# Up: weights loaded ahead of the wait for block sums, and a third product bank

## The chip, the cores and the metric

The kernel runs on one core of one Trainium2 chip. The metric is the device time of one execution in microseconds, median of the runs.

## What is computed

One layer of an encoder on 2048 tokens of width 1024, float32: a combined projection, two kinds of attention, an output projection, a squared-ReLU MLP, a gate, a norm. The change is in the MLP:

```python
hn = rms_norm(h, g_mlp[i])
h = h + jnp.square(jax.nn.relu(hn @ w_up[i])) @ w_down[i]      # w_up 1024 x 4096, w_down 4096 x 1024
```

## The kernel before, in words

The whole layer is one program; its stages follow one another without a barrier, and each engine has its list of instructions in an order written out by hand, with waits on semaphores. `Mix` (attention merge, output projection) hands over to `Up` (hn @ w_up and the squared ReLU), `Up` to `Down` (the product with w_down), `Down` to `Gate`.

**Products.** Matrices are float32, and the matmul takes them in two parts, hi (ACT makes it by a rounding copy) and lo (DVE makes it as the difference). `matmul3` (L136 to L138) is hi*hi, hi*lo, lo*hi.

**Up** (class from L1712 on) has 32 steps: 16 blocks of 256 columns of w_up (`FB` = 16), for the first and then for the second half of the tokens. A step is a 2x2 block product by Strassen's scheme in Winograd's form: 7 products of sums of blocks instead of 8. A product is 4 chunks x 3 matmuls = 12 matmuls of 128x512, a step 84. In one step n:

- `load_a` (L1757 to L1764): SP waits until the sums and splits of step n-1 no longer read the one raw buffer `a` (the last of them is s4, semaphore `a_made`), then issues two DMAs of 512 KB at L1762.
- `sum_a` (L1766): POOL makes three sums of weight blocks (L1769, L1771, L1772). `sum_s4` (L1774): DVE makes the fourth (L1779).
- `hi_a` (L1792, ACT) and `lo_a` (L1798, DVE) split the seven left operands. Each has one buffer, freed by the product of the step before that read it.
- `product(n, q)`, q = 0 to 6, on PE. Products 0, 2, 4 and 6 go to bank `a`, 1 and 3 to bank `c`, 5 to `acc_b`. Banks `a` and `c` are the two of `acc` and change places from step to step. Products 2, 4, 6 and 3 add to what their bank holds.
- Between them ACT copies the partial results out of the banks (`copy`, L2030) and DVE adds them to others (`add`, L2113). That gives u21, u22, u11; u12 is what bank `a` holds after product 6. `y` is a ReLU in place (L2038) and a square (L2034). `relu` (L2047) is the ReLU that reads bank `a` after product 6.
- `sum_s` (L1899 to L1913): POOL makes the four block sums of the results that Down wants, for each half j of the columns, after the squares of u11 and u12.
- SP stores with `store_2` (L1949: u21 and u22 as they are) and `store_1` (L1954, L1956, L1959: with the block sums).

What sets the order. ACT in step n: copy of product 0 (`p1`), split 6 of this step, copy of product 1, copy of product 2, then for the next step split 0, ReLU and square of u21, splits 1 and 2, u22, splits 3 and 4, u11, split 5, then `relu` of this step and its square. PE: product 1 of step n+1 waits for the `relu` of step n (`out` at 7 per step), since it starts anew in the bank that this reads; product 0 waits for the `add` of product 3. Product 2 waits for the copy of product 0, product 3 for that of product 1. SP, in step n: `load_a(n + 1)`, the stores left over from step n-1 (`store_1` of half 1), in some steps loads and stores for the sums of w_down (`T_STEPS`: steps 2 to 8 and 18 to 26, sums on DVE at L1886 to L1891), `store_2` of both halves, `store_1` of half 0. POOL: `sum_a(n + 1)`, `sum_s` of both halves. DVE begins no addition into a result buffer before the stores of the step before have read it.

In step 15 the activations of the second half are split as well (`switch`; `hi_b` L1850 on ACT, `lo_b` L1858 on DVE, sums L1808, L1815, L1820, L1825, all 128x2048), spread between the pieces above.

**Down** begins in the same banks: its first product (of s = 0) writes Up's bank 0 of `acc`, product 1 bank 1, product 5 the bank behind `acc_b`; `wait_added` and `wait_last` stand for Up's last readers.

Of the kernel before, what the change touches and what calls it, by code (L numbers as in the profile page):

```python
# [41 lines left out]
ACT = mybir.ActivationFunctionType  # L42
# [1669 lines left out]
class Up:  # L1712
# [3 lines left out]
    STEPS, HALVES, HT = 2 * D_FF // 256, 2, TILES // 2  # L1716
# [3 lines left out]
    def __init__(self, kit, fixed, mix):  # L1720
        self.nc, self.D, self.fixed, self.mix = kit.nc, kit.dram, fixed, mix
        quarter, part = [P, KC // 2, 512], [P, KC // 2, P]
        self.xt = place(kit, "e_xt", 0, [P, 2, KC, 512])
        homes = [32, 48, 124.25, 140.25, 156.25, 172.25, 96]
        self.b_hi = [place(kit, f"e_b_hi{q}", kb, quarter, F32R) for q, kb in enumerate(homes)]
        self.b_lo = [place(kit, f"e_b_lo{q}", kb + 8, quarter, F32R) for q, kb in enumerate(homes)]
        self.b_raw = [place(kit, f"e_b_raw{q}", kb + 8, quarter) for q, kb in enumerate(homes)]
        self.a = place(kit, "e_a", 68, [P, KC // 2, 6, P])
        homes = [188.5, 192.5, 196.5, 80, 84, 88, 92]
        self.a_hi = [place(kit, f"e_a_hi{q}", kb, part, F32R) for q, kb in enumerate(homes)]  # L1730
        self.a_lo = [place(kit, f"e_a_lo{q}", kb + 2, part, F32R) for q, kb in enumerate(homes)]
        self.s4 = place(kit, "e_s4", homes[6] + 2, part)
        self.p1, self.p7, self.u2 = (place(kit, "e_" + n, kb, [P, 512]) for n, kb in (("p1", 120), ("p7", 122), ("u2", 64)))
        self.u21, self.u22, self.u11, self.u12 = (
            place(kit, f"e_u{n}", 112 + 2 * k, [P, 512]) for k, n in enumerate(("21", "22", "11", "12")))
        self.s2 = [place(kit, f"e_s2_{j}", 66 + j, [P, 2, P]) for j in range(2)]
        self.stored_1, self.stored_2, self.stored_s = (kit.sem_pair("e_stored_" + n) for n in ("1", "2", "s"))
        self.t = [place(kit, f"e_t{k}", 14 * k, [P, 7, 512]) for k in range(2)]
        self.t_in, self.t_sum = kit.sem_pair("e_t_in"), kit.sem_pair("e_t_sum")
        with ExitStack() as mem:  # L1740
            ps = lambda name, n: mem.enter_context(kit.nc.psum_tensor("e_" + name, [P, n, 512], F32))
            ps("low", 2)
            self.acc = ps("acc", 2)
            self.acc_b = ps("acc_b", 1)
        names = "xt_in a_in prod out add a_hi a_made a_sum b_sum b_t1 b_hi b_lo b_lop y s_sum t_stored"
        self.S = {name: kit.sem("e_" + name) for name in names.split()}

    POS = (0, 1, 5, 3, 4, 2)

    def half(self, k, j):  # L1750
        return self.xt[:, j, 4 * k:4 * k + 4]
# [172 lines left out]
    def wait_last(self, eng):  # L1924
        eng.wait_ge(self.S["out"], 7 * self.STEPS)

    def wait_stored(self, eng):
        for j in range(2):
            eng.wait_ge(self.stored_1[j], 16 * self.STEPS)
            eng.wait_ge(self.stored_2[j], 32 * self.STEPS)  # L1930
            eng.wait_ge(self.stored_s[j], 16 * self.STEPS)
# [4 lines left out]
    def program(self, block, down):  # L1936
# [5 lines left out]
        def _(sp):  # L1942
# [9 lines left out]
            def store_1(n, j, u1, u2):  # L1952
# [6 lines left out]
                sp.dma_start(pairs(n, j, 0, 2), u1[:].rearrange("p (i k t) -> p i k t", i=2, k=2)  # L1959
                             ).then_inc(self.stored_1[j], 16)  # L1960

            for n in range(STEPS - 1):
                self.load_a(sp, n + 1)
                if n == 0:
                    mix.store_xt(sp, TILES - 1)
                if n:
                    store_1(n - 1, 1, self.u12, self.u22)
                if n == FB + 2:
                    self.wait_xt_used(sp, 1)
                if n in T_STEPS:  # L1970
                    m = T_STEPS.index(n)
                    if m >= 2:
                        sp.wait_ge(S["t_stored"], 32 * (m - 1))
                    if m == 0:
                        self.wait_xt_used(sp, 0)
                    self.load_t(sp, m)
                if n == T_STEPS[-1] + 2:
                    self.wait_t(sp)
                    down.load_w(sp, 0, 0)
                    for t in range(4):  # L1980
                        down.load_h(sp, 0, t)
                if n - 1 in T_STEPS:
                    self.store_t(sp, T_STEPS.index(n - 1))
                if n in range(10, 14):
                    if n == 10:
                        sp.wait_ge(S["t_stored"], 32 * T_STEPS.index(FB + 2))
                        for t in range(HT, TILES):
                            mix.wait_xt(sp, t)
                    for t in (2 * (n - 10), 2 * (n - 10) + 1):
                        self.load_xt(sp, 1, t)  # L1990
                store_2(n, 0, self.u21, 1)
                store_2(n, 1, self.u22, 2)
                store_1(n, 0, self.u11, self.u21)
            n = STEPS - 1
            self.wait_parts(sp)
# [29 lines left out]
        def _(act):  # L2025
# [15 lines left out]
            def relu(n):  # L2041
                act.wait_ge(S["prod"], Q * n + Q)
                if n:
                    act.wait_ge(self.stored_1[1], 16 * n)
                else:
                    mix.wait_xt(act, TILES - 1)
                nc.scalar.activation(self.u12[:], self.acc[:, n % 2], ACT.Relu).then_inc(S["out"], 1)  # L2047
                square(n, 4, self.u12)

            for n in range(STEPS):  # L2050
                a, c = self.acc[:, n % 2], self.acc[:, 1 - n % 2]
                switch = n + 1 == FB
                if n == 0:
                    mix.wait_products(act, TILES - 1)
# [52 lines left out]
        def _(dve):  # L2107
# [5 lines left out]
                nc.vector.tensor_tensor(out[:], acc, part[:], ALU.add).then_inc(S["add"], 1)  # L2113

            for n in range(STEPS):
                a, c = self.acc[:, n % 2], self.acc[:, 1 - n % 2]
                switch = n + 1 == FB
                if n == 0:
                    mix.h_out(dve, TILES - 2)
# [75 lines left out]
        def _(pe):  # L2195
            def product(n, q):
                z = n // FB
                out = (self.acc[:, n % 2], self.acc[:, 1 - n % 2], self.acc[:, n % 2], self.acc[:, 1 - n % 2],
                       self.acc[:, n % 2], self.acc_b[:, 0], self.acc[:, n % 2])[q]
                pe.wait_ge(S["a_made"], 8 * n + (q + 1 if q < 6 else 8))  # L2200
                if n % FB == 0:
                    self.wait_b(pe, z, q)
                if q == 0 and n:
                    pe.wait_ge(S["add"], 3 * (n - 1) + 1)
                if q == 1 and n:
                    pe.wait_ge(S["out"], 7 * (n - 1) + 7)
                if q == 2:
                    pe.wait_ge(S["out"], 7 * n + 1)
                if q == 3:
# [22 lines left out]
class Down:  # L2232
# [109 lines left out]
    def program(self, block, gate):  # L2342
# [87 lines left out]
        def _(pe):  # L2430
            def product(k, q, s):
                c, a, b = self.acc[s]
                if k % 2:
                    c, a = a, c
# [4 lines left out]
                if q == 0:  # L2439
                    if k:  # L2440
                        self.wait_sums(pe, k - 1, 3, s)
                    elif s:
                        up.wait_added(pe, 3)
                    else:
                        up.wait_added(pe, 1)
                if q == 1:
                    if k:
                        self.wait_sums(pe, k - 1, 6, s)
# [1 line left out]
                        up.wait_last(pe)  # L2450
                if q in (2, 3, 4):
                    self.wait_sums(pe, k, q - 2, s)
                if q == 5 and k:
                    self.wait_sums(pe, k - 1, 5, s)
                if q == 6:
                    self.wait_sums(pe, k, 4, s)
                for j in range(J):
# [414 lines left out]
```

## Time and profile before

| | us |
|---|---|
| median of 3 runs | 3198.47 |
| lowest, highest run | 3195.52, 3200.28 |
| profiled execution: span from first to last instruction | 3196.2 |
| profiled execution: time of its own beside the span | none is given |
| PE busy | 3116.5 |
| DVE, ACT, POOL busy | 1809.0, 1553.6, 1357.8 |
| Up, first matmul to first matmul of Down | 1678.2 to about 2323.7 |

A profile shows one execution. PE, DVE, ACT, POOL are the engines, PEld the weight loads of PE, SPq the issuing of DMAs by SP. Times are us from the first instruction; L with a number is the line of the kernel. A matmul's shown duration (0.39 us) overlaps that of the next; what counts is the distance of their starts. In brackets behind an instruction stands how long its engine stood idle before it, and what ended that. Tiles of Up begin with e_: e_a weights, e_b activations, e_acc and e_acc_b the banks, e_u results; h_ is Down, d_ is Mix.

### The profile page before, as it was taken

How to read it: one execution, taken by the hardware profiler on the slowest of the kernel's cores; microseconds unless marked ns; L12 is line 12 of the kernel's file. 1: busy time of each engine (PE TensorE's matmuls, PEld its weight loads, DVE VectorE, ACT ScalarE, POOL GpSimd, SP SyncE). 2: the span in 40 equal slices, each digit the busy share in tenths (PEclk: the TensorE clock that was granted, in tenths of full speed). 3: DMA queues.
4: the chain of work that ended last, by engine and by line, in shares of the span. 5: the costliest groups of instructions: out<-in, count | busy, mean ns of one | idle time of the engine just before them, and what ended most of it. 6: DMA issues, size and time to landing. Idle time of an engine off the chain costs nothing.

```text
span 3196.2 us, 48937 instructions
## 1 busy us (share of the span) xinstructions
PE 3116.5 (98%) x17504; PEld 2695.4 (84%) x17504; DVE 1809.0 (57%) x3106; ACT 1553.6 (49%) x2824; POOL 1357.8 (42%) x1113
## 2 busy tenths in 40 slices
PE   8999999999999999998999999899999999999998
PEld 8988889788888999997887888787778888887887
DVE  5134343898989966665556666666445545552222
ACT  4011110687888878884235555555553334333332
POOL 2123331011111146771245666666576656665222
PEclk9999999999999999999999999999999999999999
DMA  5234336303031348756754775477696678665221
GB/s 168 99 102 131 119 109 177 88 22 87 22 88 31 81 103 198 166 146 192 239 172 158 253 235 172 148 252 249 201 289 197 198 242 259 197 189 194 75 75 56
DMA packets 467407, 493.43 MB, mean 154 GB/s; under 512 B 84064, under 2 KB 377312, under 8 KB 461920
## 3 DMA queue, kind: packets, MB, share of 16 engines
q1 hardware_dynamic: 463824, 484.02, 49.6%
q10 hardware_dynamic: 3344, 6.29, 0.8%
q8 instruction: 142, 2.33, 0.3%
q14 instruction: 97, 0.79, 0.1%
HBM read 322.05 MB, written 168.17 MB: 153 GB/s over the span
## 4 chain that ended last, share of the span: by engine, by line
PE 80%; DMA 6%; POOL 5%; ACT 4%; issue 2%; DVE 1%; SPq 1%; POOLq 0%; ACTq 0%; DVEq 0%
PE c_pv L844 6%; PE h_acc L136 6%; PE h_acc L137 6%; PE h_acc L138 6%; PE a_acc L136 6%; PE a_acc L137 6%; PE a_acc L138 6%; PE b_pv L984 4%; PE c_scores L825 3%; PE c_scores L826 3%; PE c_turned L833 3%; PE b_scores L1236 3%; DMA e_a<-w_up_dram 3%; PE b_turned L1246 2%; PE f_gate_acc L136 2%
## 5 line engine op out<-in xcount | busy, mean ns | idle before, releaser
L2312 POOL TENSOR_TENSOR h_u_lo<-h_u_raw,h_u_hi 128x512 fp32r<-128x512 f32 x224 | 380.2, 1723 | 205.0 <-ACT h_u_hi L2308 204.8
L136 PE MATMUL h_acc<-h_w_hi,h_u_hi 128*128 128x512 f32 x896 | 349.9, 391 | 4.0 <-POOL h_u_lo L2312 2.6
L137 PE MATMUL h_acc<-h_w_lo,h_u_hi 128*128 128x512 f32 x896 | 349.5, 390 | 0.0
L138 PE MATMUL h_acc<-h_w_hi,h_u_lo 128*128 128x512 f32 x896 | 349.3, 390 | 0.0
L741 DVE TENSOR_REDUCE c_neg_half<-c_scores 128x1 f32<-128x1024 f32 x256 | 312.7, 1222 | 44.5 <-PE c_scores L826 44.4
L136 PE MATMUL e_acc<-e_b_hi,e_a_hi 128*128 128x512 f32 x768 | 303.3, 395 | 22.4 <-ACT e_u L2047 17.4
L2402 DVE TENSOR_TENSOR h_h<-h_acc,h_h 128x512 f32<-128x512 f32 x224 | 153.6, 689 | 300.3 <-PE h_acc L138 300.3
L698 ACT ACTIVATE c_e<-c_scores,c_neg_max 128x1024 f32<-128x1024 f32 x256 | 286.3, 1119 | 68.1 <-DVE c_neg_max L748 68.1
L138 PE MATMUL e_acc<-e_b_hi,e_a_lo 128*128 128x512 f32 x768 | 300.7, 392 | 0.0
L137 PE MATMUL e_acc<-e_b_lo,e_a_hi 128*128 128x512 f32 x768 | 300.6, 391 | 0.0
L844 PE MATMUL c_pv<-c_v,c_at 128*128 128x128 f32 x2048 | 270.3, 275 | 0.4 <-ACT c_o L712 0.4
L844 PEld LDWEIGHTS c_pv<-c_v,c_at 128*128 128x128 f32 x2048 | 248.6, 192 | 0.7 <-ACT c_o L712 0.5
L2308 ACT CAST h_u_hi<-h_u_raw 128x512 fp32r<-128x512 f32 x224 | 127.5, 617 | 228.6 <-DMA h_u_raw<-s_u 228.5
L665 POOL TENSOR_SCALAR c_mean<-c_ssq,c_eps 128x1 f32<-128x1 f32 x64 | 18.5, 289 | 506.1 <-ACT c_o_junk L719 476.3
L825 PE MATMUL c_scores<-c_kt_hi,c_qs 128*128 128x512 f32 x512 | 225.3, 440 | 7.6 <-ACT c_e L698 7.5
L1798 DVE TENSOR_TENSOR e_a_lo<-e_a,e_a_hi 128x512 fp32r<-128x512 f32 x192 | 166.3, 881 | 111.2 <-ACT e_a_hi L1792 106.5
L826 PE MATMUL c_scores<-c_kt_lo,c_qs 128*128 128x512 f32 x512 | 204.7, 400 | 0.0
L331 ACT ACTIVATE a_hl<-a_prod 128x512 fp32r<-128x512 f32 x64 | 40.5, 633 | 335.3 <-POOL a_prod L458 335.3
L136 PEld LDWEIGHTS h_acc<-h_w_hi,h_u_hi 128*128 128x128 f32 x896 | 168.5, 188 | 40.2 <-POOL h_u_lo L2312 5.2
L137 PE MATMUL a_acc<-a_xt_lo,a_w_hi 128*128 128x512 f32 x512 | 199.3, 389 | 0.0
L136 PE MATMUL a_acc<-a_xt_hi,a_w_hi 128*128 128x512 f32 x512 | 199.3, 389 | 0.0
L138 PE MATMUL a_acc<-a_xt_hi,a_w_lo 128*128 128x512 f32 x512 | 199.3, 389 | 0.0
(204 smaller groups left out, 7867.6 us busy)
## 6 DMA issues: line engine op xcount, KB each, us to landing
h_u_raw<-s_u SPq DMA_DIRECT2D x224, 256.0 KB, 3.5
s_u<-e_u SPq DMA_DIRECT2D x192, 256.0 KB, 3.2
s_qkt<-a_hl SPq DMA_DIRECT2D x128, 256.0 KB, 2.8
e_a<-w_up_dram SPq DMA_DIRECT2D x64, 512.0 KB, 4.7
h_w_raw<-s_t SPq DMA_DIRECT2D x32, 1024.0 KB, 7.9
h_w_raw<-w_down_dram SPq DMA_DIRECT2D x24, 1024.0 KB, 7.8
b_kt<-s_qkt SPq DMA_DIRECT2D x64, 256.0 KB, 9.5
e_t<-w_down_dram SPq DMA_DIRECT2D x32, 512.0 KB, 6.0
```

What stands on the lines that cost most here:

```text
L136: nc.tensor.matmul(out, lhs_hi, rhs_hi, start=first, stop=False, skip_group_check=onto)
L137: nc.tensor.matmul(out, lhs_hi, rhs_lo, start=False, stop=False, skip_group_check=onto)
L138: return nc.tensor.matmul(out, lhs_lo, rhs_hi, start=False, stop=last, skip_group_check=onto)
L698: nc.scalar.activation(e[:, n % 2, m, f * HALF:(f + 1) * HALF], bank(n, u), ACT.Exp, bias=neg_max[:, n % 2, m:m + 1], accum_out=sums[:, n ...
L741: nc.vector.tensor_reduce(neg_half[:, m, f:f + 1], bank(n, u), AX.X, ALU.max, negate=True).then_inc(S["halved"], 1)
L825: nc.tensor.matmul(found, queries, kt_hi[h % 2][:, m, cols], start=True, stop=False)
L826: ins = nc.tensor.matmul(found, queries, kt_lo[h % 2][:, m, cols], start=False, stop=True)
L844: ins = nc.tensor.matmul(pv[:, :VD], at[:, s, c], v[h % 2][:, c], start=(c == 0), stop=(c == KT - 1))
L984: ins = nc.tensor.matmul(pv[:, w % 2, s * W1:(s + 1) * W1], et[:, w % 2, s * chunks + c], v[:, BASE[p] + r * CHUNKS[p] + j + c, side:side ...
L1798: self.nc.vector.tensor_tensor(self.a_lo[q][:], raw, self.a_hi[q][:].bitcast(F32), ALU.subtract).then_inc(S["a_made"], 1)
L2312: self.nc.gpsimd.tensor_tensor(self.u_lo[q][s][:], self.u_raw[q][s][:], self.u_hi[q][s][:].bitcast(F32), ALU.subtract).then_inc(self.S["u_ ...
L2402: nc.vector.tensor_tensor(tile, bank[:], tile, ALU.add).then_inc(S["h"], 1)
```

## The change

The load of a step's weights is issued one place earlier in SP's list: load n+2 stands in step n behind `store_2` and in front of `store_1` of half 0; before it stood behind that, at the head of step n+1. Its own wait is the same. `acc` is now a tuple of three banks: `a` of step n is bank n % 3, `c` is bank (n + 1) % 3, so that step n+1 has the `c` of step n as its `a` and a bank as its `c` that step n does not use. Product 1 of step n waits for the `relu` of step n-2. Down's first products wait for other events of Up's end, as Up's last step leaves other banks.

```diff
             ps("low", 2)
-            self.acc = ps("acc", 2)
+            first = ps("acc", 2)
             self.acc_b = ps("acc_b", 1)
+            third = ps("acc_c", 1)
+            self.acc = (first[:, 0], first[:, 1], third[:, 0])
...
+    def banks(self, n):
+        return self.acc[n % 3], self.acc[(n + 1) % 3]
...
+    def wait_before_last(self, eng):
+        eng.wait_ge(self.S["out"], 7 * (self.STEPS - 1))
...
+            self.load_a(sp, 1)
             for n in range(STEPS - 1):
-                self.load_a(sp, n + 1)
                 if n == 0:
                     mix.store_xt(sp, TILES - 1)
...
                 store_2(n, 0, self.u21, 1)
                 store_2(n, 1, self.u22, 2)
+                if n + 2 < STEPS:
+                    self.load_a(sp, n + 2)
                 store_1(n, 0, self.u11, self.u21)
...
-                nc.scalar.activation(self.u12[:], self.acc[:, n % 2], ACT.Relu).then_inc(S["out"], 1)
+                nc.scalar.activation(self.u12[:], self.banks(n)[0], ACT.Relu).then_inc(S["out"], 1)
...
-                a, c = self.acc[:, n % 2], self.acc[:, 1 - n % 2]
+                a, c = self.banks(n)
...
-                out = (self.acc[:, n % 2], self.acc[:, 1 - n % 2], self.acc[:, n % 2], self.acc[:, 1 - n % 2],
-                       self.acc[:, n % 2], self.acc_b[:, 0], self.acc[:, n % 2])[q]
+                a, c = self.banks(n)
+                out = (a, c, a, c, a, self.acc_b[:, 0], a)[q]
...
-                if q == 1 and n:
-                    pe.wait_ge(S["out"], 7 * (n - 1) + 7)
+                if q == 1 and n >= 2:
+                    pe.wait_ge(S["out"], 7 * (n - 2) + 7)
...
-                        up.wait_added(pe, 1)
+                        up.wait_before_last(pe)
...
-                if q == 5 and k:
-                    self.wait_sums(pe, k - 1, 5, s)
+                if q == 5:
+                    if k:
+                        self.wait_sums(pe, k - 1, 5, s)
+                    elif s == 0:
+                        up.wait_added(pe, 1)
```

## Rows read from the trace of the kernel before

**Rows 1.** The page: busy time of PE, share of the span, instructions

```profile
PE 3116.5 (98%) x17504; PEld 2695.4 (84%) x17504; DVE 1809.0 (57%) x3106; ACT 1553.6 (49%) x2824; POOL 1357.8 (42%) x1113
```

**Rows 2.** Table of stretches: length, busy us (instructions) of each engine, granted clock, DMA share, GB/s

```profile
1702.30:1726.40 24.10, 20.81 (x85) 16.81 (x86) 12.74 (x15) 13.66 (x26) 12.08 (x12) 0.93 0.41 131
...
1726.40:1821.60 95.20, 95.20 (x422) 78.86 (x421) 61.70 (x70) 50.10 (x87) 60.42 (x55) 1.00 0.74 240
...
1821.60:1900.60 79.00, 77.21 (x337) 62.76 (x336) 51.43 (x58) 42.29 (x76) 48.19 (x44) 1.00 0.72 238
...
1995.80:2028.30 32.50, 22.87 (x86) 17.78 (x85) 27.30 (x20) 21.31 (x28) 18.70 (x12) 0.84 0.28 89
...
2028.30:2124.10 95.80, 95.68 (x421) 78.66 (x420) 60.46 (x67) 51.46 (x91) 59.67 (x55) 1.00 0.68 221
...
2124.10:2304.70 180.60, 174.34 (x758) 141.10 (x758) 111.10 (x126) 94.86 (x165) 107.75 (x99) 1.00 0.70 230
```

**Rows 3.** Groups of instructions, steps 1 to 31 of Up: busy, mean ns, idle before

```profile
L136 PE MATMUL e_acc<-e_b_hi,e_a_hi 128*128 128x512 f32 x744 | 293.7, 395 | 21.2 <-ACT e_u L2047 17.4 <-ACT e_p L2030 2.9 <-DVE e_u L2113 0.6
```

**Rows 4.** Timeline of PE: start, duration, instruction, idle time before and its releaser

```profile
1708.56 0.76 PE L136 MATMUL e_acc<-e_b_hi,e_a_hi 128*128 128x512 f32 x1 [3.29 <-ACT e_u L2047]
...
2005.42 0.77 PE L136 MATMUL e_acc<-e_b_hi,e_a_hi 128*128 128x512 f32 x1 [6.71 <-ACT e_u L2047]
...
2011.96 0.77 PE L136 MATMUL e_acc<-e_b_hi,e_a_hi 128*128 128x512 f32 x1 [2.15 <-ACT e_p L2030]
...
2203.39 0.39 PE L136 MATMUL e_acc<-e_b_hi,e_a_hi 128*128 128x512 f32 x1
...
2207.24 0.47 PE L136 MATMUL e_acc<-e_b_hi,e_a_hi 128*128 128x512 f32 x1 [0.97 <-ACT e_u L2047]
```

**Rows 5.** Timelines of ACT, DVE, SP's queue and POOL, steps 25 and 26

```profile
2197.77 1.29 POOL L1769 TENSOR_TENSOR e_a<-e_a 128x512 f32<-128x512 f32 x1 [2.28 <-DMA e_a<-w_up_dram]
...
2206.51 0.59 ACT L2047 ACTIVATE e_u<-e_acc 128x512 f32<-128x512 f32 x1
...
2207.24 1.23 DVE L1779 TENSOR_TENSOR e_s<-e_a 128x512 f32<-128x512 f32 x1
...
2210.24 0.36 SPq L1954 DMA_DIRECT2D s_u<-e_u  x1
...
2211.79 1.10 SPq L1762 DMA_DIRECT2D e_a<-w_up_dram  x2
...
2217.43 0.62 ACT L1792 CAST e_a_hi<-e_a 128x512 fp32r<-128x512 f32 x1 [3.85 <-DMA e_a<-w_up_dram]
...
2217.47 1.30 POOL L1769 TENSOR_TENSOR e_a<-e_a 128x512 f32<-128x512 f32 x1 [1.97 <-DMA e_a<-w_up_dram]
...
2226.21 0.59 ACT L2047 ACTIVATE e_u<-e_acc 128x512 f32<-128x512 f32 x1
```

**Rows 6.** Timelines of ACT, SP's queue and DVE, steps 1, 15 and 16

```profile
1708.99 0.57 ACT L2030 COPY e_p<-e_acc 128x512 f32<-128x512 f32 x1
...
2007.73 0.36 SPq L1954 DMA_DIRECT2D s_u<-e_u  x1
...
2011.24 0.57 ACT L2030 COPY e_p<-e_acc 128x512 f32<-128x512 f32 x1
...
2014.79 1.22 DVE L1779 TENSOR_TENSOR e_s<-e_a 128x512 f32<-128x512 f32 x1
...
2020.31 0.69 DVE L2113 TENSOR_TENSOR e_u<-e_acc,e_u 128x512 f32<-128x512 f32 x1 [0.73 <-PE e_acc L138]
```

**Rows 7.** SP's line L1954, 64 stores: from issue to landing

```profile
DMA to landing us min/median/max: 2.1/2.4/5.5
```

**Rows 8.** Timelines of DVE and POOL, step 14: two that meet

```profile
1962.84 2.82 DVE L1808 TENSOR_TENSOR e_xt<-e_xt 128x2048 f32<-128x2048 f32 x1
...
1963.59 2.66 POOL L1910 TENSOR_TENSOR e_s<-e_u,e_u 128x256 f32<-128x256 f32 x1
```

**Rows 9.** SP's line L1949, 64 stores: from issue to landing

```profile
DMA to landing us min/median/max: 2.1/3.6/9.5
```

More of the change, by code:

```diff
@@ L2115, in _ @@
             for n in range(STEPS):
-                a, c = self.acc[:, n % 2], self.acc[:, 1 - n % 2]
+                a, c = self.banks(n)
                 switch = n + 1 == FB
@@ L2197, in product @@
                 z = n // FB
-                out = (self.acc[:, n % 2], self.acc[:, 1 - n % 2], self.acc[:, n % 2], self.acc[:, 1 - n % 2],
-                       self.acc[:, n % 2], self.acc_b[:, 0], self.acc[:, n % 2])[q]
+                a, c = self.banks(n)
+                out = (a, c, a, c, a, self.acc_b[:, 0], a)[q]
                 pe.wait_ge(S["a_made"], 8 * n + (q + 1 if q < 6 else 8))
```

## The prediction

> **What bounds the kernel now.** Read the page first: PE is busy for 98% of the span [rows 1]. What can be won on a share like that is little, and it has to be time in which PE stands still. A table of stretches then shows where it does. The stretches are cut at the first matmul of a step of Up. Five steps from 1726.4 on (5 x 84 = 420 matmuls) take 95.20 us with PE busy in all of it: 0.2267 us a matmul, 2.72 us a product of 12, 19.04 us a step. Four steps from 1821.6 on take 79.00 instead of 76.16, nine from 2124.1 on take 180.60 instead of 171.36, five from 2028.3 on take 95.80 instead of 95.20. Step 1 takes 24.10 instead of 19.04, step 16 takes 32.50 instead of 19.04 [rows 2]. The groups of instructions say on whom PE waits: of its 21.2 us of idle time ahead of the first matmul of a product, 17.4 end with the relu, ACT L2047 [rows 3]. The timeline of PE puts each of these waits at the same place, product 1 of a step; rows for steps 1, 16 and 26 stand for 15, and one shows where step 26 begins [rows 4].
>
> The wait is plain in the code: product 1 of step n+1 writes the bank that the relu of step n reads. It can be met as long as the relu ends within the 2.72 us of product 0. The timeline of step 26 shows why it isn't [rows 5]. The step begins at 2203.39, product 1 could follow 2.72 later, at 2206.1, and begins at 2207.24 [rows 4]. Product 6 of step 25 ended at about 2203.6 (0.2 for its last matmul), yet the relu begins at 2206.51: ACT works in order, and stands behind the splits of the weights of step 26. Those come late from the load: s4 of step 26 ends at 2208.47, which is all that the load for step 27 needs, but SP issues it at 2211.79, since the store of L1954 ahead of it waits for POOL's block sums until 2210.24, and two more stores follow. It lands at 2217.4, where ACT had waited 3.85 us and POOL 1.97 us. So there is a loop (load, sums and splits of the weights, squares, block sums on POOL, SP's store, next load), and in the steps that lose time it takes 19.6 to 20.3 us, more than PE's 19.04: two passes of POOL's L1769 lie 19.70 apart [rows 5].
>
> **Part 1, the load in front of the block sums.** No instruction is added or dropped. Two DMAs of 512 KB are issued once s4 is made. The gain at the source is 2211.79 - 2208.47 = 3.3 us per step of this kind, and the loop is cut: load, sums and splits up to s4 remain. From the load's landing (2217.4) to the relu (2226.21) it is 8.8 us, from the relu to the end of s4 2.0 (2206.51 to 2208.47), from there to landing 5.6 (2211.79 to 2217.4): 16.4 us, less than 19.04 [rows 5]. POOL's own loop is next: of the 19.70 us between two L1769, 1.97 are the wait for this DMA, so 17.7 are work and order; of the 31 passes, one of which stands here, none but the switch's has more than 18.0. Slack 1.0 us. Both loops shorter than PE's, the relu begins when product 6 is done, and product 1 of the next step doesn't wait. This part alone takes away the waits of steps 7 to 10 and 21 to 30, also a late product 6 in step 29, where DVE stood behind the same late weights: 2.84 + 9.24 + the greater part of 0.60.
>
> What SP moves it past: store_1(n,0), four waits and three DMAs, now stands behind the wait for s4. In a normal step s4 is ready before the sums (2208.47 against 2210.24), so it costs nothing; the DMAs' issue takes 1.1 us and fits in that gap. In step 15, where the second half's activations are split, s4 ends only at 2016.0, and the store that went out at 2007.73 will go out at about 2017.1, behind 1 MB. Its waiter is DVE's addition at 2020.31 [rows 6], and a store of this line lands in 2.1 to 5.5 us, median 2.4 [rows 7]: late by 0 to 2.3 us. That addition has cover: product 6, which needs the one after it, begins at 2025.6 (one product before the end of the step at 2028.3). I take 0, and keep 0 to 2 us as bound.
>
> **Part 2, the third bank.** Product 1 now waits for the relu of two steps ago, long done. In steps 7 to 10 and 21 to 30 it finds nothing left to take; it is the second cover over the same wait. It counts where the relu is late for another reason.
> Step 1: product 1 could begin at 1705.1 (its step at 1702.3) and begins at 1708.56 [rows 4]; the mean granted clock of the step is 0.93 [rows 2], which is 3.4 us at 1.2 instead of 2.4 GHz, or 1.5 us lost. Wait and slow clock make up the 5.1 us. With the change it begins at 1705.1 and product 2 follows once ACT has copied product 0. That copy is behind the late relu and its square in ACT's order, at 1708.99 for 0.57 [rows 6]: product 2 at 1709.7 instead of 1712.8 (1708.56 + 2.72 + 1.5 of slow clock), and the step ends 3.0 us earlier. This supposes that PE, idle for 1.7 us there, keeps its clock. With the same fall it would be 1.5. In step 16 the clock fell after an idle time of 2.15 us [rows 2, 4]; 1.7 is less, and I take 3.0, bound 1.5. The Trainium skill ("TensorE: Matmul & The Clock Gate", "What's actually happening") says that the clock is throttled by default and that activity releases it; by that alone the dip could come here too, and the sum would be 14.2 instead of 15.7.
> Step 16: product 1 would begin at 1998.6 instead of 2005.42, but product 2 still waits for the copy at 2011.24, which ACT makes after three splits of activations of 128x2048, and product 3 for the copy after s4 [rows 4, 6]. Neither moves. The 6.7 us wait turns into a longer one one product later: 0. If POOL gets ahead a little in step 15, up to 1 us may come of it.
> Step 17: its rest of the 0.60.
> Down's first products wait for other events of the last step than before, all long past or the same; 0, with 1 us to either side for its start, where ACT waits for loads.
>
> **The sum.** 2.84 + 0.60 + 9.24 = 12.7 (steps 7 to 10, 17 to 21, 22 to 30), and 3.0 in step 1: 15.7 us. Nothing behind Up gives it back: PE is the bound of Down and the gate. Of the profiled execution the span alone is shown, 3196.2 us; it lies within the runs (3195.52 to 3200.28) and 2.3 under their median, 3198.47. Against the span: 3180.5; carried over to the median: 3182.8.
>
> **A rule that speaks against it.** POOL's L1910 takes 2.66 us beside a DVE instruction of 2.82 us, elsewhere 1.07 or 0.74 [rows 8]. The Trainium skill, "SBUF — State Buffer", "Who interferes with whom", says that a DVE instruction with two SBUF inputs and a GpSimd one that reads SBUF share a port, and the later one is blocked for the whole of the other. The trace agrees. The change moves POOL's work against DVE's, so these meetings will fall differently; the rival below has what that may cost.
>
> **Rivals.** (A) POOL becomes the pace. For: slack is but 1.0 us a step. If in the 16 steps with sums of w_down on DVE POOL meets it more often, by four sums at 1.07 instead of 0.74 (1.3 us) up to one at 2.66 instead of 1.07 (1.6 us) [rows 8], 0.3 to 0.6 a step are lost behind the slack: 0.45 x 16 = 7.2, time 3190.0. Against: the sums of w_down already run beside POOL in the 18.0. Chance 0.08.
> (B) The load doesn't get faster, because its wait for s4 becomes the late one, or DMA time is what counts. Then only the bank works: it lets the relu be later by 1.6 us (one product more, 2.72, less square and copy, 1.15), once for each run of late steps, as the loop stays at 19.7: 1.6 x 2 + 0.4 + 3.0 = 6.5, time 3192.0. Against: the four numbers from rows 5. Chance 0.07.
> (C) Slower. The stores of a step now queue behind 1 MB of load. Counted from the start of product 6 of step n, the store leaves at 6.3 us (additions, squares, three sums); the addition of product 3 that waits for it has to begin by 16.3, so that it, a split and the next addition (0.69 + 1.23 + 0.69) end before product 6 of the next step, at 19.04. That leaves 10 us to land. L1954 took at most 5.5 [rows 7], but L1949 in the same queue up to 9.5 [rows 9]. If it were 9.5 and 2.8 more for the load's bytes, each of 16 steps with heavy traffic would lose 2.3: 37 - 15.7 = 21 slower, 3219.6. From 1.4 us per such step on it is a loss. Chance 0.04.
> (D) More than forecast: step 16 and the start of Down gain 1 to 3 us, 3180. Chance 0.06. Forecast: 0.75.
>
> **Range and chances.** 0.2% (6.4 us) is about what a measurement of this kernel can tell from no change. The forecast with its bounds (1.5 less in step 1, 2 for the switch, 1 for Down, 1.5 for the runs' scatter) covers 3179 to 3187; A and B reach to 3192; C is left out, and the edge of B. Range 3178.5 to 3191.5. Faster: forecast, D, A and a third of B, less what I don't know of: 0.87; same 0.08; slower 0.05.
>
> **What would show it.** In the profile after: PE's waits for ACT L2047 gone from e_acc, stretches of steps 2 to 15 and 17 to 31 at 19.04 each; L1762 issued within 0.1 us after L1779 ends in each step; POOL's waits for this DMA, 1.97 us in step 26, cut to nothing or nearly; a wait for the copy L2030 of 1.5 us in step 1 and of about 10 in step 16; Up over by 2289. Wrong would be: steps of 19.5 with PE waiting for L2030 or for a_lo (A or B), or DVE waiting for s_u (C).

## The result, and the profile after

The changed kernel takes **3182.65 us** (median of 4 runs, 3178.32 to 3183.42), the kernel before on the same chip 3199.38 (4 runs, 3195.52 to 3200.53). The ratio is 0.9947, with a 95% interval of 0.9933 to 0.9961: 16.7 us faster. The forecast was 3182.8, the range 3178.5 to 3191.5. The profiled execution after took 3183.42 us with a span of 3181.6, so 1.8 us lie around the span. All accounts below are of spans: 3196.2 before, 3181.6 after, 14.6 less.

The page of after gives the busy times, and then what stood still. PE kept its share of 98% of a shorter span [rows 1]:

```profile
PE 3111.3 (98%) x17504; PEld 2696.2 (85%) x17504; DVE 1777.9 (56%) x3106; ACT 1558.7 (49%) x2824; POOL 1349.4 (42%) x1113
```

The table of stretches of after, cut at the first matmul of steps 0, 1, 2, 15, 16, 17 and 31 (length, busy us and instructions of PE, PEld, DVE, ACT and POOL, granted clock, DMA share, GB/s), answers to [rows 2]:

```profile
1678.50:1704.20 25.70, 22.34 (x95) 17.70 (x93) 17.33 (x18) 14.59 (x18) 13.54 (x6) 0.93 0.31 113
...
1704.20:1725.40 21.20, 19.44 (x84) 15.80 (x85) 11.84 (x14) 12.81 (x24) 12.29 (x12) 1.00 0.44 137
1725.40:1972.90 247.50, 247.50 (x1093) 204.96 (x1092) 142.44 (x174) 137.42 (x238) 153.10 (x144) 1.00 0.71 230
1972.90:1992.60 19.70, 19.38 (x86) 15.72 (x85) 16.45 (x11) 11.80 (x16) 16.85 (x11) 1.00 0.42 134
1992.60:2025.70 33.10, 23.64 (x86) 18.37 (x85) 27.41 (x22) 20.16 (x29) 19.19 (x11) 0.79 0.29 94
2025.70:2292.20 266.50, 266.50 (x1177) 220.70 (x1176) 158.73 (x192) 149.08 (x255) 164.19 (x155) 1.00 0.71 235
```

Steps 2 to 14 take 247.5 us, 13 x 19.04, with PE busy in all of it; steps 17 to 30 take 266.5, 14 x 19.04. That is the floor that the prediction worked with, and all of the 12.7 us that lay above it is gone. Step 1 takes 21.2 instead of 24.1 at a granted clock of 1.00 instead of 0.93. Three stretches went the other way: step 0 (25.7; 24.1 before), step 15 (19.6; 19.0) and step 16 (33.1; 32.4).

The groups of instructions of after, steps 1 to 31, show where PE still waits in Up; the third bank is a tile of its own, e_acc_c [rows 3]:

```profile
L136 PE MATMUL e_acc<-e_b_hi,e_a_hi 128*128 128x512 f32 x496 | 194.6, 392 | 9.6 <-ACT e_p L2040 9.1 <-DVE e_u L2123 0.3 <-DVE e_a_lo L1803 0.2
...
L136 PE MATMUL e_acc_c<-e_b_hi,e_a_hi 128*128 128x512 f32 x248 | 97.0, 391 | 2.1 <-ACT e_p L2040 2.1
```

The 17.4 us of waits for the relu are gone. What is left are waits for ACT's copies: 1.73 in step 1, 7.37 and 2.10 in step 16. The timeline of PE has them; product 1, where the relu held it before, is not among them [rows 4]:

```profile
1711.70 0.47 PE L136 MATMUL e_acc<-e_b_hi,e_a_hi 128*128 128x512 f32 x1 [1.73 <-ACT e_p L2040]
...
1989.74 0.47 PE L136 MATMUL e_acc<-e_b_hi,e_a_hi 128*128 128x512 f32 x1 [0.32 <-DVE e_u L2123]
2005.53 0.77 PE L136 MATMUL e_acc<-e_b_hi,e_a_hi 128*128 128x512 f32 x1 [7.37 <-ACT e_p L2040]
2013.08 0.47 PE L136 MATMUL e_acc_c<-e_b_hi,e_a_hi 128*128 128x512 f32 x1 [2.10 <-ACT e_p L2040]
```

The timelines of SP's queue, DVE, ACT and POOL of after, around the end of step 25 and in step 26, answer to [rows 5]:

```profile
2197.23 0.60 ACT L2057 ACTIVATE e_u<-e_acc 128x512 f32<-128x512 f32 x1 [0.19 <-PE e_acc L138]
...
2197.69 1.23 DVE L1784 TENSOR_TENSOR e_s<-e_a 128x512 f32<-128x512 f32 x1
...
2198.95 0.92 SPq L1767 DMA_DIRECT2D e_a<-w_up_dram  x2
2200.69 0.37 SPq L1962 DMA_DIRECT2D s_u<-e_u  x1
...
2205.90 1.28 POOL L1774 TENSOR_TENSOR e_a<-e_a 128x512 f32<-128x512 f32 x1
...
2208.84 0.63 ACT L2048 ACTIVATE e_u<-e_u 128x512 f32<-128x512 f32 x1 [2.34 <-DVE e_u L2123]
```

The load goes out 0.03 us after s4 has ended (2197.69 + 1.23), 3.3 before, and the store behind it; the same 0.03 us stand ahead of all the loads from step 1 on. POOL's first sum doesn't wait for the DMA (1.97 before). The relu waits for PE's last matmul of the step and for nothing else (ACT idle for 0.19 us), and ACT now stands idle for additions, which PE itself paces. The list of waits over Up (us in total, times, longest) says the same: ACT's and POOL's for the load, 96.0 and 73.8 us before, are 8.3 and 17.1.

```profile
ACT e_u L2048 <- DVE e_u L2123: 92.8, 84, 5.5
...
POOL e_a L1774 <- DMA e_a<-w_up_dram: 17.1, 11, 6.5
...
ACT e_a_hi L1797 <- DMA e_a<-w_up_dram: 8.3, 4, 4.3
```

The account of the 14.6 us, span against span:

| stretch | change, us | forecast |
|---|---|---|
| start of Up | +0.3 | 0 |
| step 0 | +1.65 | 0 |
| step 1 | -2.9 | -3.0 |
| steps 7 to 10, 17, 21 to 30 | -12.7 | -12.7 |
| step 15 | +0.6 | 0 |
| step 16 | +0.7 | 0 |
| last step of Up and Down | -2.2 | 0 ± 1 |

### The profile page after: what moved, and what is told of

Its sections match the earlier page's. It is cut to its first block, busy times and chain, and to the rows that moved or that the text cites. A ratio compares the mean times of both kernels' runs of the same rounds, so it can differ in the third digit from the quotient of the medians.

```text
span 3181.6 us, 48936 instructions
## 1 busy us (share of the span) xinstructions
PE 3111.3 (98%) x17504; PEld 2696.2 (85%) x17504; DVE 1777.9 (56%) x3106; ACT 1558.7 (49%) x2824; POOL 1349.4 (42%) x1113
## 4 chain that ended last, share of the span: by engine, by line
PE 92%; POOL 2%; DVE 2%; issue 1%; DMA 1%; ACT 1%; SPq 0%; POOLq 0%; DVEq 0%; ACTq 0%
PE c_pv L844 7%; PE h_acc L136 6%; PE h_acc L137 6%; PE h_acc L138 6%; PE a_acc L138 6%; PE a_acc L136 6%; PE a_acc L137 6%; PE b_pv L984 4%; PE c_scores L825 4%; PE c_scores L826 3%; PE e_acc L136 3%; PE e_acc L137 3%; PE e_acc L138 3%; PE c_turned L833 3%; PE b_scores L1236 3%; PE b_turned L1246 2%
## 5 line engine op out<-in xcount | busy, mean ns | idle before, releaser
L136 PE MATMUL e_acc<-e_b_hi,e_a_hi 128*128 128x512 f32 x520 | 204.7, 394 | 10.7 <-ACT e_p L2040 9.1
L137 PE MATMUL e_acc<-e_b_lo,e_a_hi 128*128 128x512 f32 x520 | 203.8, 392 | 0.0
L138 PE MATMUL e_acc<-e_b_hi,e_a_lo 128*128 128x512 f32 x520 | 203.6, 392 | 0.0
L138 PEld LDWEIGHTS h_acc<-h_w_hi,h_u_lo 128*128 128x128 f32 x896 | 168.6, 188 | 35.1
```

The costliest lines, as they stand in the source:

```text
L136: nc.tensor.matmul(out, lhs_hi, rhs_hi, start=first, stop=False, skip_group_check=onto)
L137: nc.tensor.matmul(out, lhs_hi, rhs_lo, start=False, stop=False, skip_group_check=onto)
L138: return nc.tensor.matmul(out, lhs_lo, rhs_hi, start=False, stop=last, skip_group_check=onto)
```

## The experiments

The forecast rests on three claims: the load alone takes the waits of the ordinary steps, the bank alone takes only part of them, and the store held back at the switch is covered. Each was run by itself.

**The load alone.** The kernel before, with only SP's order changed and two banks:

```
+            self.load_a(sp, 1)
             for n in range(STEPS - 1):
-                self.load_a(sp, n + 1)
...
                 store_2(n, 1, self.u22, 2)
+                if n + 2 < STEPS:
+                    self.load_a(sp, n + 2)
                 store_1(n, 0, self.u11, self.u21)
```

> The kernel before with the load moved, and its two banks. Theory (the late relu is the end of a loop through the load; the bank is a second cover): the waits for the relu L2047 go in steps 7 to 10 and 21 to 30, each such step is back at 19.04 us, and only step 1 (24.1) and step 17 (0.3 over) keep theirs: about 12.3 us less in Up and up to 2 in Down's start, 3199.4 - 13.3 = 3186. Rival (the bank does it, and the load isn't what is late): waits at product 1 stay, time above 3195.

Measured: 3184.47 us (5 runs) against 3201.57, ratio 0.9949 (0.9935 to 0.9962). Its table of stretches (steps 1, 2 to 14, 16, 17 to 30):

```profile
1705.80:1730.15 24.35, 21.03 (x84) 16.97 (x85) 12.00 (x15) 14.81 (x27) 12.22 (x13) 0.93 0.40 130
1730.15:1977.67 247.52, 247.52 (x1093) 204.96 (x1092) 139.84 (x172) 135.29 (x235) 152.53 (x144) 1.00 0.71 229
...
1997.30:2031.60 34.30, 25.52 (x86) 19.75 (x85) 27.16 (x22) 21.30 (x30) 19.64 (x12) 0.80 0.28 92
2031.60:2298.10 266.50, 266.50 (x1177) 220.70 (x1176) 161.88 (x191) 147.39 (x254) 163.97 (x155) 1.00 0.72 235
```

All 27 ordinary steps are at the floor with two banks. Step 1 keeps its wait for the relu (3.30 us, next row) and its clock of 0.93, and so its 24.3 us: the 3 us of that step are what the bank brings. That is a reading of the traces. The times don't show it: 3184.47 without the bank, 3180.69 to 3182.65 with it, and the intervals of the ratios (0.9935 to 0.9962 without, 0.9933 to 0.9961 with it) are nearly the same. The 3186 that were expected lie within this interval too.

```profile
1712.13 0.47 PE L136 MATMUL e_acc<-e_b_hi,e_a_hi 128*128 128x512 f32 x1 [3.30 <-ACT e_u L2049]
```

**The bank alone.** The changed kernel with `load_a` put back at the head of the loop:

```
-            self.load_a(sp, 1)
             for n in range(STEPS - 1):
+                self.load_a(sp, n + 1)
...
-                if n + 2 < STEPS:
-                    self.load_a(sp, n + 2)
                 store_1(n, 0, self.u11, self.u21)
```

> The changed kernel with the load back behind store_1, three banks kept. Theory: ACT's times are those of the old loop (19.6 to 20.3 us a step in steps 7 to 10 and 21 to 30), and the third bank only lets PE run about 1.6 us further ahead of it, once per run of late steps. What step 1 gains is taken back by step 8, since ACT's loop hasn't moved. Waits now at product 2, for the copy. 3 to 5 us less than before: 3194.4 to 3196.4. Rival (the bank alone is enough): 3183, steps at 19.04.

Measured: 3206.00 us (11 runs) against 3201.57, ratio 1.0012 (1.0003 to 1.0021). This expectation failed, and its sign with it: alone, the bank doesn't gain; by this interval it loses a little, 0.1%, with 0.2% at the upper end. The relu waits are gone, and others are there. The groups of PE:

```profile
L136 PE MATMUL e_acc<-e_b_hi,e_a_hi 128*128 128x512 f32 x492 | 193.8, 394 | 20.3 <-ACT e_p L2038 13.5 <-DVE e_u L2121 6.6 <-DVE e_a_lo L1803 0.2
...
L136 PE MATMUL e_acc_c<-e_b_hi,e_a_hi 128*128 128x512 f32 x248 | 98.6, 398 | 8.9 <-DVE e_u L2121 8.8 <-ACT e_p L2038 0.2
```

The new waits are for an addition of DVE, 15.4 us in all, ahead of product 6, which goes on in the bank that this addition, that of product 4, has to read first. The timeline of SP's queue, ACT, DVE and PE in step 8, where the wait is longest:

```profile
1853.57 1.20 SPq L1767 DMA_DIRECT2D e_a<-w_up_dram  x2
...
1857.81 2.03 SPq L1885 DMA_DIRECT2D e_t<-w_down_dram  x2
...
1861.34 0.62 ACT L1797 CAST e_a_hi<-e_a 128x512 fp32r<-128x512 f32 x1 [8.01 <-DMA e_a<-w_up_dram]
...
1861.99 1.21 DVE L1803 TENSOR_TENSOR e_a_lo<-e_a,e_a_hi 128x512 fp32r<-128x512 f32 x1 [5.83 <-ACT e_a_hi L1797]
...
1863.12 0.68 DVE L2121 TENSOR_TENSOR e_u<-e_acc_c,e_p 128x512 f32<-128x512 f32 x1
...
1863.95 0.56 PE L136 MATMUL e_acc_c<-e_b_hi,e_a_hi 128*128 128x512 f32 x1 [3.08 <-DVE e_u L2121]
```

Read it from the bottom. PE waits for the addition of product 4; DVE, in order, has the first split of the next step's weights ahead of it; that waits for ACT's split, and ACT for the load, which is issued late as before and lands 7.8 us after its issue (5.6 in step 26 of the kernel before). PE got ahead of its weights by the third bank and met the same late load at another instruction. The steps 8, 23 and 27, with waits of 3.08, 2.95 and 2.97 us, take 23.8 to 24.0 us, and the granted clock of the stretch around step 8 falls:

```profile
1847.00:1871.30 24.30, 21.22 (x87) 17.07 (x86) 14.30 (x17) 12.08 (x23) 13.07 (x12) 0.93 0.67 218
```

Against the floor the 28 steps from 2 to 30 without step 16 lose 22.6 us here (589.5 us to the start of step 31, less 33.8 for step 16 and 533.1 for the 28), and 12.7 in the kernel before. Steps 8, 23 and 27 have 14.5 of the 22.6: 9.0 in the three waits, the rest at the lower clock behind them and in shorter delays.

**The bank alone, and DVE's order mended.** If the place of the split on DVE were the cause, the addition put ahead of it would bring the bank's gain back:

```
                 add(n, 3, self.u21, c, self.u2, 3, self.stored_2[0], 32)
-                if n + 1 < STEPS and n:
-                    self.lo_a(dve, n + 1, 0)
                 add(n, 4, self.u22, a, self.p7, 2, self.stored_2[1], 32)
...
-                    for q in range(int(n > 0), 3):
+                    for q in range(3):
                         self.lo_a(dve, n + 1, q)
```

> bank_only with DVE's second addition of a step in front of its split of the late weights, in every step. Theory (bank_only lost because PE ran ahead, and product 6 then waited for an addition that stands in DVE's list behind the split of weights not landed): the waits of product 6 on DVE go; what is left are ACT's copies, behind the late relu. 3 to 5 us less than the kernel before, some 8 less than bank_only. Rival (the bank itself, or its collisions, cost time): no better than bank_only.

Measured: 3205.82 us (11 runs) against 3201.03, ratio 1.0015 (1.0006 to 1.0024). The 3 us waits are gone, and the time is the same, so the gain that was expected of it failed too. Two rows of PE, from steps 27 and 28 of this kernel, show where it went:

```profile
2242.86 0.47 PE L136 MATMUL e_acc<-e_b_hi,e_a_hi 128*128 128x512 f32 x1 [0.73 <-DVE e_u L2121]
...
2252.09 0.47 PE L136 MATMUL e_acc<-e_b_hi,e_a_hi 128*128 128x512 f32 x1 [0.79 <-ACT e_p L2038]
```

In steps 21 to 30 nearly each step has a wait of this size, for a copy at product 2, an addition at product 6, or both, and takes 19.2 to 21.6 us; the 28 steps lose 19.7 us against the floor, at a granted clock of 1.00 in all of them. Whichever instruction PE meets, the loop through the late load still sets the pace, and neither the bank nor DVE's order did what the load's place does. Why this loop is even a little longer than before isn't shown. One part of it can be read: over the loads of steps 5 to 11 and 21 to 30, from the first issue to the landing of both DMAs, the mean is 5.7 us before, 6.2 in the bank alone and 5.9 here.

**A dose of the suspected wait.** In the changed kernel the load goes behind the stores of both halves:

```
                 if n:
                     store_1(n - 1, 1, self.u12, self.u22)
+                    self.load_a(sp, n + 1)
...
-                if n + 2 < STEPS:
-                    self.load_a(sp, n + 2)
                 store_1(n, 0, self.u11, self.u21)
```

> The changed kernel with the load one place later than in the kernel before, behind the block-sum stores of both halves. Theory (the loop sets the step wherever it is longer than PE's 19.04): the load leaves about 4.5 us later than at the old place, so a step takes about 24 us where w_down is summed (16 steps) and 22 to 23 elsewhere (14): about 130 us over the changed kernel, 3290 to 3330. Rival (the load's time is mostly hidden and the relu late for another reason): under 3230.

Measured: 3315.95 us (2 runs), ratio 1.0362 (1.0343 to 1.0381), as forecast. The load now waits for POOL's sums of both halves. Up to 2350 us (step 27), PE waits 52.1 + 30.3 us for DVE's additions ahead of product 6, and 10.7 more for copies (PE's groups):

```profile
L136 PE MATMUL e_acc<-e_b_hi,e_a_hi 128*128 128x512 f32 x427 | 177.1, 415 | 62.8 <-DVE e_u L2122 52.1 <-ACT e_p L2039 10.7
...
L136 PE MATMUL e_acc_c<-e_b_hi,e_a_hi 128*128 128x512 f32 x216 | 90.8, 420 | 30.3 <-DVE e_u L2122 30.3
```

The 28 steps from 2 to 30 without step 16 take 23.8 us on average, where 22 to 24 were expected, and lose 132 us against the floor. The idle time of PE ahead of its products is 88 of these; nearly all of the rest is the lower clock behind the waits (17 of the 28 stretches have a granted clock of 0.87 to 0.94).

With three banks the load in front of the sums, behind the first half's and behind both gives ratios of 0.9947, 1.0012 and 1.0362. That is the lever of this change.

**The store held at the switch.** In step 15 alone, `store_1` ahead of the load:

```
-                if n + 2 < STEPS:
+                if n + 2 < STEPS and n != FB - 1:
                     self.load_a(sp, n + 2)
                 store_1(n, 0, self.u11, self.u21)
+                if n == FB - 1:
+                    self.load_a(sp, n + 2)
```

> The changed kernel, but in step 15 alone the load of step 17's weights stands behind the store as before. Theory: the wait of DVE for the store ahead of step 16's addition of product 3 (3.16 us in the changed kernel's trace) goes, but product 6 had cover: time within 1 us of 3182.7. Rival (the held store is what makes steps 15 and 16 1.3 us longer than before): 1 to 2 us less.

Measured: 3182.35 us (5 runs), ratio 0.9937 (0.9922 to 0.9952), no difference that can be told, as expected. The changed kernel's rows of SP and DVE at the switch show what is covered:

```profile
2011.83 0.92 SPq L1767 DMA_DIRECT2D e_a<-w_up_dram  x2
2012.80 0.51 SPq L1962 DMA_DIRECT2D s_u<-e_u  x1
```

```profile
2018.54 0.69 DVE L2123 TENSOR_TENSOR e_u<-e_acc_c,e_u 128x512 f32<-128x512 f32 x1 [3.16 <-DMA s_u<-e_u]
...
2020.43 0.69 DVE L2123 TENSOR_TENSOR e_u<-e_acc,e_p 128x512 f32<-128x512 f32 x1 [0.60 <-PE e_acc L138]
```

The addition is released by the store, but the 3.16 us are not the store's. DVE is idle from 2015.4, product 3, which it has to wait for as well, has its last matmul at 2016.83 and ends at about 2017.4, and the store lands at 2018.4: the store holds DVE for about 1 us. With the store ahead of the load the same idle time stands there, and its releaser is PE:

```profile
2018.92 0.69 DVE L2125 TENSOR_TENSOR e_u<-e_acc_c,e_u 128x512 f32<-128x512 f32 x1 [3.20 <-PE e_acc_c L138]
```

So the half of the expectation on DVE failed: the wait doesn't go, since product 3 ends as late there. In the changed kernel's second profile it is 3.20 us for PE too. The next addition, which product 6 needs, waits only for PE (last row of the changed kernel). That the switch costs nothing therefore has two reasons: the cover that the prediction named, and a product 3 that is nearly as late as the store.

**The waits of step 16.** The longest idle time that is left is PE's wait for the copy in step 16. ACT's copies of products 0 to 2 were put between the last splits of the activations and ahead of the split of s4, and DVE's addition of product 4 ahead of a split:

```
                 if switch:
-                    for q in range(4, Q):
-                        self.hi_b(act, 1, q)
+                    a, c = self.banks(FB)
+                    copy(FB, 0, self.p1, a, 3)
+                    self.hi_b(act, 1, 4)
+                    copy(FB, 1, self.p7, c, 2)
+                    self.hi_b(act, 1, 5)
+                    self.hi_b(act, 1, 6)
...
-                if n + 1 < STEPS and n:
+                if n + 1 < STEPS and n and n != FB:
                     self.lo_a(dve, n + 1, 0)
...
-                    for q in range(int(n > 0), 3):
+                    for q in range(int(n > 0 and n != FB), 3):
                         self.lo_a(dve, n + 1, q)
```

> The changed kernel, with ACT's copies of products 0, 1 and 2 of step 16 put between the splits of the last three activation parts, instead of behind them and behind s4's split, and DVE's second addition of step 16 in front of its split of the late weights. Theory: PE's 7.4 and 2.1 us of waits in step 16 are order on ACT, not work: product 2 begins at about 2000 instead of 2005.5, product 6 at 2016 to 2018 instead of 2023: 5 to 7 us less, 3176 to 3178. Rival (DVE's splits of the activations bound step 16 in any order): 0 to 2 us less.

Measured: 3183.28 us (5 runs), ratio 0.9943 (0.9930 to 0.9956): nothing gained, where 5 to 7 us were expected. Its PE and DVE in step 16:

```profile
1999.54 0.47 PE L136 MATMUL e_acc<-e_b_hi,e_a_hi 128*128 128x512 f32 x1 [1.95 <-ACT e_p L2040]
...
2020.39 0.77 PE L136 MATMUL e_acc<-e_b_hi,e_a_hi 128*128 128x512 f32 x1 [7.19 <-DVE e_u L2131]
```

```profile
2017.77 0.69 DVE L2131 TENSOR_TENSOR e_u<-e_acc_c,e_u 128x512 f32<-128x512 f32 x1 [2.93 <-DMA s_u<-e_u]
...
2019.55 0.69 DVE L2131 TENSOR_TENSOR e_u<-e_acc,e_p 128x512 f32<-128x512 f32 x1 [1.08 <-DMA s_u<-e_u]
```

The wait for the copy fell from 7.37 to 1.95 and came back as 7.19 four products later: DVE is the late one there, with its splits of 128x2048 and with two stores behind the load: the one of half 0 that the change holds back (2.93 us), whose cover is now gone, and the one of half 1 (1.08), which stands behind this load in the kernel before too. So the last two edits belong together, and both were run in one kernel, beside the changed kernel once more, unedited:

> switch_copies_first with the load of step 17's weights behind the store in step 15. Theory (with the copies first, what held product 6 of step 16 for 7.2 us was DVE's addition, and that waited 2.93 and 1.08 us for the held store, queued behind 1 MB): the addition starts at about 2015 instead of 2017.8, product 6 at 2017 to 2018 instead of 2020.4, and its clock doesn't fall: 3 to 5 us less than the changed kernel, 3178 to 3180. Rival (DVE's splits alone hold it): within 1 us of the changed kernel.

> The changed kernel once more, unedited, beside the three below on the same chip: 3182.7 within 1.5 us, 16 to 18 us under the kernel before.

Measured: 3180.78 us (ratio 0.9942, 0.9929 to 0.9956) with both edits, 3180.69 us (0.9940, 0.9927 to 0.9952) unedited, 5 runs each. The stretches of step 16, first with both edits, then unedited:

```profile
1993.50:2024.10 30.60, 22.81 (x86) 17.71 (x85) 25.67 (x20) 18.02 (x25) 19.20 (x11) 0.89 0.30 94
```

```profile
1992.40:2026.60 34.20, 23.75 (x86) 18.69 (x85) 27.80 (x22) 21.27 (x30) 19.53 (x12) 0.80 0.28 92
```

The trace has step 16 shorter by 3.6 us, the medians show nothing, so the 3 to 5 us expected of both edits weren't found. The five runs of the unedited kernel lie 8 us apart (3176.75 to 3184.90), so a gain of 3 us stays open; no version was shown to be faster than the changed one. Its own expectation, 3182.7 within 1.5, was missed by 0.5, and it ran 20.3 us under the kernel before, not 16 to 18. The trace also shows what the theory of both edits left out. The first addition starts at 2016.24 without waiting, but product 6 still waits 5.20 us for the next one, and that waits for the store of half 1:

```profile
2019.07 0.69 DVE L2133 TENSOR_TENSOR e_u<-e_acc,e_p 128x512 f32<-128x512 f32 x1 [2.14 <-DMA s_u<-e_u]
```

## Why the prediction was right, point by point

- **The loop, and the load's place (12.7 us).** Right, and shown by both halves: the load alone brings all ordinary steps to 19.04, and each later place of the load costs time. The 3.3 us at the source are borne out by the issue 0.03 us after s4. That the loop is now shorter than 19.04 follows from PE's unbroken steps; its 16.4 us aren't measured, since PE sets the pace.
- **Step 1 (3.0 us).** Measured 2.9. The wait for the copy is 1.73 us where 1.7 was reckoned (1.5 in the list of signs), and the clock stayed at 1.00 in this step. The Trainium skill ("TensorE: Matmul & The Clock Gate", "What's actually happening") says that the clock is throttled by default and that activity releases it, and by that the dip could have come here too; the trace shows none after this idle time, here and in the rerun (21.15 us). The load alone, without the bank, has the dip (0.93) behind its 3.30 us wait.
- **POOL as the pace (rival A).** Not seen: POOL's sum of the weights begins in step 27 at 2224.93, 19.03 after 2205.90, which is PE's pace.
- **Stores behind 1 MB (rival C).** Not seen in the steps from 2 on, but nearly in step 1, which the prediction has no term for: the store issued at 1712.90, behind the load, takes 6.6 us to land (5.5 at most before [rows 7]), and DVE's addition waits for it 2.2 us past the end of product 3. The addition after it ends at 1722.25 and product 6 begins at 1722.70, so 0.45 us of cover were left. In the rerun the wait is 4.90 us and the cover 1.0. The list of signs took "DVE waiting for s_u" for one of C; it is there in two steps, and neither cost PE time.

```profile
1719.65 0.69 DVE L2123 TENSOR_TENSOR e_u<-e_acc_c,e_u 128x512 f32<-128x512 f32 x1 [5.91 <-DMA s_u<-e_u]
```

  At the switch the place was right and the cover as stated: the addition about 1 us late by the store, within the 0 to 2.3 reckoned, product 6 not. In the rerun the store landed at 2017.85, before product 3 had ended, and held nothing.
- **Bank alone (rival B).** Its condition didn't hold, and its price was wrong as well: 6.5 us of gain were forecast for a bank that works alone, a loss of about 4 us was measured. The step that failed is "it lets the relu be later by 1.6 us ... as the loop stays at 19.7": the slack was counted at one waiter of the bank, and the next one in the loop, product 6 with its addition behind a split of the same late weights, wasn't priced. Why the bank alone is even slower than the kernel before is shown only in part: ahead of each of the three waits of 3 us the weights land 7.6 to 8.2 us after the first issue (5.6 in the step that the prediction followed), and the clock falls behind them; why the landing is slower isn't settled. With DVE's order mended no landing is that slow (6.9 at most) and no clock falls, the loss is spread and nearly as large, and no run tells why.
- **Step 15 (+0.6) and the port.** Forecast as something that would "fall differently", priced at 0. Before, the step took 19.04. Now product 6 waits 0.32 us for an addition that stands behind a DVE instruction of 3.38 us, which took 2.82 in the kernel before (first before, then after), while POOL sums the weights (third row):

```profile
1987.62 2.82 DVE L1815 TENSOR_TENSOR e_b_raw<-e_xt 128x2048 f32<-128x2048 f32 x1
```

```profile
1983.91 3.38 DVE L1820 TENSOR_TENSOR e_b_raw<-e_xt 128x2048 f32<-128x2048 f32 x1
```

```profile
1981.81 3.33 POOL L1774 TENSOR_TENSOR e_a<-e_a 128x512 f32<-128x512 f32 x1
```

POOL's first sum took 1.28 us in step 26 and 3.33 here; but it took 3.34 in step 15 of the kernel before as well, so POOL's delay is not what is new, DVE's 0.56 us more is. The Trainium skill ("SBUF — State Buffer", "Who interferes with whom") says that a DVE instruction with two SBUF inputs contends with a GpSimd one that reads SBUF, and the order of issue decides who blocks. POOL's row agrees: its sum begins beside an earlier DVE split, which ends at 1983.99, and ends 1.15 us after that, near its usual 1.28. DVE's row agrees in part: POOL runs on for 1.15 us, and DVE loses 0.56. No run isolated it.
- **Step 16 (0, up to 1 gained; measured +0.7).** Product 2 waits 7.37 us, less than the 10 named: the copy of product 0 comes earlier, product 2 begins 12.9 us into the step (2005.53 less 1992.6) and not 16.2 [rows 2, 4]. This isn't the bank's doing, since with the load alone it is 13.0 too (2010.25 less 1997.30), and with the bank alone product 2 waits 11.74 us. Product 3, whose copy stands behind s4, begins 20.5 us into the step instead of 21.5 (2013.08 less 1992.6; 2017.29 less 1995.8), so the 1 us that the prediction held possible did come. But products 3 and 4 then take 7.15 us where they took 5.5, as the matmuls run at the lower clock for longer behind the longer wait (0.79 in the stretch, 0.84 before), and that gives back 1.6. "Neither moves" was wrong for both copies, and the clock behind a longer wait wasn't priced.
- **Step 0 (+1.65).** Missed; the prediction has no term for it. No wait of PE's is new in it; the matmuls that follow the transposes run at the lower clock for a few us, 0.93 in the stretch and 1.00 before. The last section has the rows. What decides it is open.
- **Down (-2.2 where 0 ± 1 stood).** Before, Down's first products waited 1.39 us for ACT's relu and 2.37 for POOL; after, 1.80 and 0.17 for POOL (rows below). The bound of 1 us was too narrow: the wait for POOL ahead of the second of these products is 2.2 us shorter, and the prediction had only looked at ACT's waits for loads there. In the rerun the two waits are 2.38 and 0.29, so part of it varies; no run isolated it.

```profile
2324.11 0.50 PE L136 MATMUL h_acc<-h_w_hi,h_u_hi 128*128 128x512 f32 x1 [1.80 <-POOL h_u_lo L2322]
...
2331.66 0.50 PE L136 MATMUL h_acc<-h_w_hi,h_u_hi 128*128 128x512 f32 x1 [0.17 <-POOL h_u_lo L2322]
```

One sign on the list failed, "Up over by 2289" (2304.7 less 15.7, the start of the last step): that step begins at 2292.2. The start of Up and steps 0, 15 and 16 hold the 3.2 us.

So the total of 14.6 against 15.7 is the two main terms within 0.1 us, and four small ones of either sign that come to +1.1 us with the start of Up; that these nearly cancelled is luck. It is luck as well that the median lies within 0.2 us of the forecast: the four runs are 5 us apart, and the median of the rerun is 2 us lower.

## What to carry to other kernels

Where an engine at 98% waits a little in many steps, look for a loop of other engines that is longer than the engine's own step (19.7 against 19.04 here), and cut it at its source; another buffer for the one that waits moves the wait to the next instruction of the same loop (the bank alone: 1.0012). A queue that works in order is such a source: here the two DMAs of a load stood behind a wait that they didn't need. And price a second cover at nothing where the first holds: of the gain here the load has nearly all; the bank has, by the trace, the 3 us of one step where its own wait counted.

## What the runs showed of the hardware beside that

- The same idle time doesn't always bring the same clock. PE waits 2.06 us ahead of the transposes in step 0 of the kernel before, and 2.09 after. The second matmul behind them, in PE's timeline of before and then of after:

```profile
1687.14 0.39 PE L137 MATMUL e_acc<-e_b_lo,e_a_hi 128*128 128x512 f32 x1
```

```profile
1688.21 0.63 PE L137 MATMUL e_acc<-e_b_lo,e_a_hi 128*128 128x512 f32 x1
```

The next one starts 0.23 us later in the first (2.4 GHz) and 0.42 in the second (1.2 GHz). Of the ten profiles taken in all, eight have the slow matmuls in this place and two (the kernel before, and the bank with DVE's order mended) don't, all with a wait of 2.06 to 2.09 us. Behind the waits of 1.7 us in step 1, which eight of the profiles have, none has them.
- A DMA of 512 KB landed in 3.5 to 6.1 us in the changed kernel (median 4.3), in 3.9 to 6.1 in the kernel before (median 4.7), and in up to 7.7 (median 4.8) in the bank alone. What makes three of the loads slow there isn't shown. The stores and the next 1 MB that follow the slow one of step 8 (2.7 and 4.2 us behind its issue) follow the load of the step before at the same distances, and both DMAs of that had landed after 5.5 us, not 7.8; the slowest of the three, 8.2 us, has no such 1 MB behind it.
